# Issuing half of the first weight blocks of a decoder step from a second queue

## The diff under test

The odd blocks 1, 3, ..., 13 are issued by ScalarE on its own queue, ahead of its first wait. SyncE skips them, and issues the even ones and everything from block 14 on as before. Slots, semaphores and what waits on them stay.

```diff
@@ block.sync
                 sp.dma_start(xT[:, ks, :], a["x"][:, ks, :]).then_inc(x_in[half], 16)
             for i in range(len(BLOCKS)):
+                if i < RING and i % 2:
+                    continue
                 if i >= RING:
@@ block.scalar
             fn = nc.scalar.activation
 
+            for i in range(1, RING, 2):
+                act.dma_start(ring[:, i % RING, :], a["weights"][i]).then_inc(slot_in[i % RING], 16)
             act.wait_ge(small_in, 16)
```

## The program it belongs to

```python
mod = (silu(c) @ w_ada + b_ada)              # shift, scale, gate, twice
h = rms_norm(x, g1) * (1 + sc1) + sh1
u, q, k, v, ga, gb = split(h @ w_in)
a, new_pool = pool_mix(u, pool_prefix, pos)  # windows of 2, 4, 8, 16 tokens
o = attn(q, k, v, sinks)                     # window of 128
merged = sigmoid(ga) * (a @ w_a) + sigmoid(gb) * (o @ w_b)
x = x + gt1 * (merged @ w_out)
h2 = rms_norm(x, g2) * (1 + sc2) + sh2
x = x + gt2 * (square(relu(h2 @ w_up)) @ w_down)
y = rms_norm(x, gf)
```

## The kernel as it stood

| | before |
|---|---|
| time, median of 3 runs | 276.06 us (274.98 to 277.26) |
| profiled execution, its own time | 273.97 us |
| its span, slowest core (core 3) | 272.2 us (all cores: 269.9 to 272.2) |
| TensorE busy | 249.7 us, 92% |
| VectorE / ScalarE / GpSimd busy | 101.2 / 46.4 / 23.2 us |
| read from memory | 82.58 MB, 307 GB/s over the span |
| one block, from issue to landing | 33.4 us, median of 77 |

### One profiled run, no edit

One profiled execution on the slowest core, in us unless ns is written; L12 is line 12 of the kernel. 1 busy time (PEld: TensorE's weight loads), 2 busy tenths in 40 slices (PEclk: granted clock), 3 DMA queues, 4 the chain that ended last, 5 costly groups with the idle time before them and its releaser, 6 DMA issues.

```text
span 272.2 us, 5258 instructions; the slowest of 8 cores (269.9 to 272.2 us)
## 1 busy us (share of the span) xinstructions
PE 249.7 (92%) x2281; PEld 236.8 (87%) x2281; DVE 101.2 (37%) x223; ACT 46.4 (17%) x130; POOL 23.2 (9%) x48
## 2 busy tenths in 40 slices
PE   0559999899999999999999989999999999999990
PEld 0349989799999979899799989999999999999990
DVE  0550202015499688694500113214443604221003
ACT  4210101051157312011300113111110000013001
POOL 1000000000560004621000000000000000003001
PEclk9986989998898999898998999888888999999998
DMA  7999999999999999999999999999999999997002
GB/s 173 310 341 325 356 337 341 334 348 337 346 335 342 331 324 335 338 347 338 347 338 344 343 337 340 338 326 314 354 326 350 329 347 348 336 341 232 7 0 79
DMA packets 13215, 83.79 MB, mean 308 GB/s; under 512 B 1928, under 2 KB 2952, under 8 KB 3336
## 3 DMA queue, kind: packets, MB, share of 16 engines
q1 hardware_dynamic: 13192, 83.46, 91.0%
HBM read 82.58 MB, written 0.87 MB: 307 GB/s over the span
## 4 chain that ended last, share of the span: by engine, by line
PE 66%; DMA 28%; SPq 2%; DVE 1%; ACT 1%; DVEq 0%; issue 0%
DMA ring<-in_weights 28%; PE psum L577 22%; PE psum L344 19%; PE psum L379 9%; PE psum L484 6%; PE psum L543 4%; PE psum L358 2%; SPq L279 2%; PE psum L323 1%; PE psum L445 1%; PE psum L458 1%; DVEq L148 0%; DVE inv L825 0%; SPq L273 0%; PE psum L363 0%
## 5 line engine op out<-in xcount | busy, mean ns | idle before, releaser
L577 PEld LDWEIGHTS psum<-wide,ring 128*128 128x128 f32 x512 | 58.6, 192 | 0.4 <-issue 0.4
L577 PE MATMUL psum<-wide,ring 128*128 128x132 f32 x512 | 59.0, 278 | 0.0
L379 PE MATMUL psum<-early,ring 128*128 128x132 f32 (+2 forms) x256 | 39.3, 315 | 1.3 <-ACT early L860 1.3
L379 PEld LDWEIGHTS psum<-early,ring 128*128 128x128 f32 x256 | 36.4, 208 | 4.0 <-DMA ring<-in_weights 1.7
L344 PE MATMUL psum<-pair,ring 128*128 128x132 f32 x256 | 34.8, 309 | 0.0
L344 PEld LDWEIGHTS psum<-pair,ring 128*128 128x128 f32 x256 | 34.7, 223 | 0.0
L642 DVE SCALAR_TENSOR_TENSOR early<-ring,c_pad,early 128x512 f32<-128x512 f32 (+1 forms) x28 | 27.8, 1034 | 16.8 <-DMA ring<-in_weights 16.8
L543 PE MATMUL psum<-pair,ring 128*128 128x132 f32 x256 | 31.6, 287 | 1.4 <-DMA ring<-in_weights 0.7
L543 PEld LDWEIGHTS psum<-pair,ring 128*128 128x128 f32 x256 | 30.9, 199 | 2.1 <-DMA ring<-in_weights 1.9
L653 DVE TENSOR_TENSOR mod<-psum,small 128x8 f32<-128x8 f32 x8 | 1.3, 164 | 57.6 <-PE psum L363 57.6
L344 PE MATMUL psum<-early,ring 128*128 128x132 f32 x160 | 21.7, 301 | 0.4 <-DMA ring<-in_weights 0.4
(11 more groups left out here) (154 smaller groups left out, 189.7 us busy)
## 6 DMA issues: line engine op xcount, KB each, us to landing
ring<-in_weights SPq DMA_DIRECT2D x77, 1024.0 KB, 33.4
xT<-in_x SPq DMA_DIRECT2D x2, 520.0 KB, 5.7
table<-in_table SPq DMA_DIRECT2D x1, 640.0 KB, 33.5
out_y<-x SPq DMA_DIRECT2D x2, 198.0 KB, 2.2
out_y<-x SPq DMA_DIRECT2D x1, 132.0 KB, 1.9
small<-in_small SPq DMA_DIRECT2D x1, 115.0 KB, 2.5
out_u<-ub SPq DMA_DIRECT2D x1, 68.0 KB
out_k<-kT SPq DMA_DIRECT2D x1, 64.0 KB
```

The source lines that it names most:

```text
L379: last = mm(psum[:, bank, cols], w[:, j, kk, :], hT[:, k, FROM[name[0]]:NX], start=k == 0 and cols.start == 0, stop=k == DK - 1, skip_grou ...
L577: last = mm(to[:, 0:NQ], w[:, k, :], hid[:, f, :], start=f == 0, stop=f == FK - 1)
```

## Timing with the edit

Change in run time: +3.0%.

The changed kernel takes 284.69 us (median of 5 runs) against 276.06 us on the same chip: 8.6 us slower by the medians; the ratio is 1.0296, 95% interval 1.0253 to 1.0338, or 8.2 us. The profiled execution took 284.69 us (before: 273.97 us), with spans of 279.4 to 282.9 us over the cores (before: 269.9 to 272.2 us).

The account below looks back on a forecast made before the run. TensorE and the DMA engines were both taken as nearly saturated. By packets, 12 - 1 - 2 = +9 us; by bytes, 6.4 - 1 - 2 = +3.4 us; leaning to packets, it took +8: 284 us, range 278.5 to 288.

Parts of the forecast that it names:

- Queues that share by rows: DMA start: the two queues alternate by packet, so block 2 lands 4 MB later, 12 us; sum +9 us.
- one by bytes: DMA start: the two queues share by bytes, so block 2 lands 2.15 MB later, 6.4 us; sum +3.4 us.
- What counts is the load ahead of the urgent transfers: SyncE's queue: block 2 stands behind small, x and block 0, 4.15 MB; by packets, 5 MB of ScalarE's goes along.
- A fuller DMA start gives 1 us back: Kernel start: filling the thin DMA start with the second queue gives back about 1 us.
- The waits of TensorE absorb 2 us: TensorE, 50 to 205 us: a late start can be won back only by some 2 us of its waits.
- the rival outcome: TensorE's delay is absorbed, as the sooner-starting DMA stream sets later landings: 275.5 us; chances: within 1% 0.10, faster 0.03.
- The issues on ScalarE and the later `x` cost nothing: Kernel start: ScalarE's seven issues and later x cost nothing; x's chain at 8.70 us has slack before 18.69 us.

## Review

### Why the prediction was right, and which of its steps were off

The prediction was 284 us, range 278.5 to 288 us; the measured time is 284.69 us.

**The cause.** The main cause of the slowdown is that TensorE starts its first projection 11 to 13 us later (31.87 against 18.69 us on core 3; medians over the cores 30.8 and 19.3 us) and has almost no idle time in which to make it up. The seven blocks of 1 MB on ScalarE's queue share the DMA engines from the first microsecond with `small`, `x` and block 0 on SyncE's, so these and block 2 behind them land late: block 0 at 25.8 us, not 12.0 us, and block 2 at 31.8 us, not 18.3 us. The first projection needs both, block 0 by way of the modulation, which was ready at 31.5 us. That a late start is enough was shown on a second chip by the kernel before with nothing changed but 12 us of copies on ScalarE ahead of the first projection: it took 294.13 us, where the kernel before took 288.41 us and the changed kernel 292.01 us. The granted clocks of these three differ too, so the sizes are less sure there than the direction.

**Queues that share by rows: right.** The prediction leaned to an alternation by rows, 12 us, over one by bytes, 6.4 us. Measured were 13.2 us on core 3, and 11.5 us between the medians of the cores. When the second half of `x` landed, at 18.8 us, the two queues had moved 470 and 446 packets, but 1.49 and 3.29 MB. With ScalarE's blocks cut into rows of 4 KB, on a third chip, `x` landed at 14.2 us, after 483 and 458 packets, 1.60 and 1.69 MB, and block 0 at 20.6 us, not at 25.8 us. The Trainium skill, "DMA: Bandwidth & Descriptors", section "Queues, rings and completion order", says that each DMA engine serves its queues in turn and drains a whole packet, typically 9 to 17 descriptors, before it switches. The trace agrees with the turns, but not with their length. From 3.0 to 5.0 us SyncE's queue began 61 packets (from 48 to 109) and ScalarE's 59 (from 15 to 74), all of SyncE's from the 128 rows of `small`, 8 on each engine, which had landed whole by 3.2 us in the kernel before and did so by 8.0 us now. So the turns were shorter than 8 rows here, and the equal counts fit turns of one row; the order on a single engine is not shown.

**What counts is the load ahead of the urgent transfers: right.** With the same seven blocks on ScalarE's queue, but `x` in front of them there, the first projection began at a median of 22.7 us on the second chip, not at 30.5 us as with the change, and the time was that of the kernel before (ratio 1.0013, 0.9983 to 1.0043). The 3 us by which it was still late (19.6 us before) come from block 1, which then shares its turns with block 2 and lands at 18.4 us, not at 15.6 us. The reverse holds as well: on the third chip two blocks on the second queue that aren't needed before 40 us put the first projection off to 26.84 us on the slowest core.

**A fuller DMA start gives 1 us back: wrong.** By 15 us the DMA engines had moved 3.65 MB on core 3 after the change and 3.77 MB before (rates of five stretches of 3 us, times their length). Nor did the second queue bring rate later: 337 GB/s from 40 to 50 us against 340. The Trainium skill, "DMA: Bandwidth & Descriptors", section "Issuing engines are not separate DMA queues", says that transfers end up on the same 16 DMA engines whichever engine issues them. The trace agrees: the rates with one queue and with two are the same to 1%.

**The waits of TensorE absorb 2 us: right, for this chip.** Its idle time from 50 to 205 us shrank by 2.2 us on core 3, from 2.85 to 0.65 us. The size belongs to the chip and its clock (a mean of 0.92 here). On the second chip the slowest core ran at 1.00 up to 126 us and had 8.57 us of such idle time, and the same change cost 3.6 us. On the third, two blocks on the second queue cost nothing (0.9972, 0.9942 to 1.0003), though the first projection began 6 to 7 us late. So the rival outcome, a delay that is absorbed whole, did not come about here, but a smaller delay on another chip was absorbed.

**The issues on ScalarE and the later `x` cost nothing: right, by a margin not seen then.** Seven issues took 5.08 us, and the sigmoid behind them waited for `small` until 8.06 us in any case. The last step of `x`'s own chain ended at 25.8 us, 5 us ahead of the tile that it goes into. Fourteen issues of half the size held ScalarE for 23.76 us, and that kernel took 307.14 us.

That the forecast of 8 us lies so close to the 8.6 us measured is partly luck. On core 3 the delay was 13.2 us and not 12 less 1, and its span grew by 10.7 us (272.2 to 282.9 us), while the forecast had been taken down from 9 to 8 us out of doubt. The 8.6 us stand between the medians, and the profiled run of the kernel before (273.97 us) was 2.1 us faster than its median (276.06 us). What makes its runs differ by that much is not shown.

### What to carry to other kernels

Two issue queues share the DMA engines about row for row. Bulk transfers on a second queue, even ones that aren't needed for long, go in turn with every urgent transfer on the first, whose short rows lose most (the 115 KB of `small` took 7.3 us and not 2.5 us). Keep one queue in the order of need, or put the urgent transfers at the heads of both queues; here the second still left the first projection 3 us late. A late start costs the delay less the idle time of the busiest engine, which is read from its busy time in stretches and can differ from chip to chip. An engine that computes should issue few transfers ahead of its work: seven held ScalarE for 5.08 us, fourteen for 23.76 us.

### What was not expected of the hardware

Two other chips ran the kernel before in 288.41 and 289.59 us, not 276.06 us. The DMA rate was the same (334 to 342 GB/s from 50 to 205 us on the slowest core of one of them), the granted clock was not: 1.00 up to 126 us and 0.81 from 158 us to the end of the matmuls, against 0.84 to 1.00 in changing stretches on the first chip. On the other die of that chip it was 0.81 from 70 to 205 us. The Trainium skill, "TensorE: Matmul & The Clock Gate", section "Seeing it yourself", tells of a current limiter that takes a die's clock to 13/16 once three of its cores run dense matmuls. The level of 0.81 agrees with that. The onset does not: TensorE was busy on all eight cores from some 20 us on, and the clock was 1.00 for 40 to 100 us more in that trace. In the trace of the changed kernel one of the dies stayed at 1.00 from 50 to 245 us. What sets it off is not shown here.

When the changed kernel was profiled on that chip, the cores of one die had mean clocks of 0.979 to 0.991 and spans of 267.3 to 268.3 us, those of the other 0.897 to 0.906 and 285.4 to 289.1 us, with first projections equally late (30.2 to 31.9 and 29.8 to 31.6 us). From 205 to 245 us TensorE still idled for 0.6 to 1.8 us on the die with the full clock, and not at all on the other. With the clock at full the stream of blocks sets the pace, and TensorE has time to make a late start up; with the clock reduced it has not.

The first transfer on a second queue was slow to come through beside a filled first queue, in the one trace of a kernel in which ScalarE issues its seven blocks only after `x` has landed: 11.9 us for 1 MB, with the DMA engines at 322 to 352 GB/s meanwhile. In the first 4.2 us after its issue (9.59 to 13.8 us) the first queue moved 191 packets and the second none; from 14 to 21.5 us they moved 172 and 166.
